# Spreading the final gain row with TensorE, normalising in quarters, and constant products ahead of the last down weights

## The chip, the cores and the metric

The kernel runs on one core of one Trainium2 chip. The metric is device time in microseconds (us) of one execution. The median of three runs of the kernel before is 731.26 us.

## The reference

The model is two layers on one sequence of 256 tokens with 1024 features, all in float32. A layer is a mixer (an mLSTM in layer 0, a sparse attention in layer 1) and then a mixture of experts, each added to the residual `h`. The end is an RMS norm with a gain vector of 1024 numbers.

```python
def rmsnorm(x, g):
    y = xf * lax.rsqrt(jnp.mean(xf * xf, axis=-1, keepdims=True) + RMS_EPS)
    return (y * g.astype(jnp.float32)).astype(x.dtype)

def reference(x, ...):
    h = x
    for layer in range(DEPTH):
        h = h + mixer(rmsnorm(h, ...), ...)          # mLSTM, or sparse attention
        h = h + hier_moe(rmsnorm(h, moe_norm[layer]), ...)
    return rmsnorm(h, final_norm)
```

`hier_moe` has 32 experts of hidden size 256, of which a token uses two. For expert e it computes `silu(x @ w_gate[e]) * (x @ w_up[e])`, weighs it, and multiplies by `w_down[e]` (256 by 1024). All weights of all 32 experts are read from memory in both layers.

## The kernel before

**Tiles.** Tokens lie on 128 partitions in two tiles (t = 0, 1). `h` is one buffer of 128 partitions by 2 tiles by 1024 features. Results of TensorE go to eight banks of 128 by 512 float32. Weights come through a ring of six slots of 2 MB each, filled by DMAs that SyncE (SP) issues in program order on one queue. SP waits for a slot to be used before it loads it again.

**A mixture of experts** (`moe(layer)`, written once for each engine) works on quads of four experts, eight quads a layer. The first turn, the loop and the last turn have two quads each. For each quad TensorE (PE) multiplies the gathered tokens by the gate weights and then by the up weights into bank 4 (L1860). ACT makes the silu (L802), DVE the product (L1246), PE turns it (L1869, L1872) into bank 7, ACT copies bank 7 to SBUF (L804), and PE multiplies by the down weights into banks 5 and 6 (L1903). DVE and ACT copy these to `Y` (L1254, L806), and PE combines `Y` into banks 0 to 3 (L1821), which sum over all quads. The combine of a quad normally waits until the next quad's up products.

**The last quad of a layer** has no next quad. Its down weights are loaded by columns: for b = 0 and then b = 1, two DMAs of 1 MB each bring 512 of the 1024 columns of four experts (L568). PE, in its own program order, does this for each b: wait for that load (`arrived`), eight down products (L1894, two records each in the trace), wait for the copy to `Y`, two combining products (`combine_last`, L1830, again two records each). DVE then adds the two banks of that half to `h` (L1268).

**What follows layer 0** is PE turning `h` (L1969) and the key and value projections (L1631), which start when `h` is whole, and then the attention.

**What follows layer 1** is the end of the kernel. ACT squares the four quarters of `h` (two tiles by two column halves) and sums them (L683). DVE makes the mean square (L952, L953), POOL the power -0.5 (L653). DVE multiplies `h` by this and by the gain, one instruction of 128 by 1024 for each tile (L1546), and SP stores each tile as 512 KB (L642). The gain had been loaded by SP behind all weights of layer 1, as a DMA that reads the 4 KB row once for each of 128 partitions (L639).

**`keep_busy(b, n)`** (L1606) issues n products of a constant 128 by 128 by a constant 128 by 512 into bank b, with nobody reading the result. The kernel before calls it in some places, none of them in the last quad.

The steps of the prediction touch `load_moe` and the stores on SP, `squares` on ACT, the end of `moe` on DVE, and the `else` branch of `turn` on PE.

Of the kernel before, what the change touches and what calls it, by code (L numbers as in the profile page):

```python
# [29 lines left out]
P = 128  # L30
D = 1024
S = 256
T = S // P
# [96 lines left out]
def build(nc, x, mlstm_norm, mlstm_w_in, mlstm_gate_bias, mlstm_head_norm, mlstm_w_out, kv_norm, kv_w,  # L130
# [7 lines left out]
    with ctx:  # L138
# [3 lines left out]
        def sem(name):  # L142
            return ctx.enter_context(nc.semaphore(name))
# [19 lines left out]
        xs = sb("xs", [P, T, KT, P])  # L163
# [147 lines left out]
        ex7 = [cut(512 * i, 512 * i + MAX_EXTRA * NE, ("p (x e) -> p x e", {"e": NE})) for i in range(3)]  # L311
        exr = [sb(f"exr{i}", [P, MAX_EXTRA]) for i in range(5)]

        gfin = xs[:, 0, :, :].rearrange("p k q -> p (k q)")
        res = cut(1024, 3072, ("p (t n) -> p t n", {"t": T}))

        load_in = [sem(f"load_in{i}") for i in range(RING)]
# [9 lines left out]
        diagA_ready, row_done, row_ready, hr_ready, numc_ready = map(sem, ("diagA_ready", "row_done", "row_ready", "hr_ready", "numc_ready"))  # L327
        const_in = sem("const_in")
        small_in = sem("small_in")
        gfin_in = sem("gfin_in")  # L330
        out_done = sem("out_done")
        h_ready = sem("h_ready")
        sq_ready = sem("sq_ready")
# [4 lines left out]
        dve_step = sem("dve_step")  # L338
        act_step = sem("act_step")
        const_ready = sem("const_ready")  # L340
        dve_final = sem("dve_final")
        terms = sem("terms")
        neghalf_ready = sem("neghalf_ready")

# [135 lines left out]
        def _(sp):  # L480
# [28 lines left out]
            def load_moe(layer):  # L509
# [74 lines left out]
                with sp.If(n_top > WIN):  # L584
                    sp.wait_ge(spare_used, 4 * (layer + 1))
                    sp.wait_ge(spare2_used, 4 * (layer + 1))
                    sp.wait_ge(q["table"], 1)

                    def again(j):
                        e = sp.value_load(table[0:1, ds(j + T_XID, 1)], min_val=0, max_val=NE - 1)  # L590
                        for m, w in enumerate((moe_w_gate, moe_w_up)):
                            sp.dma_start(area[:, 2048 * m:2048 * (m + 1)], w[layer, ds(e, 1)].rearrange("o (p k) f -> p (o k f)", k=KT)).then_inc(q["w"], 16)
                        sp.dma_start(x_down, moe_w_down[layer, ds(e, 1)].rearrange("o (p f) d -> p (o f) d", p=P)).then_inc(q["w"], 16)

                    again(0)
                    with sp.Fori(1, MAX_EXTRA) as j:
                        sp.wait_ge(q["down"], j)
                        again(j)
                    sp.wait_ge(q["down"], MAX_EXTRA)
                turn(TURNS - 1, last=True)  # L600

            for half in range(2):
# [32 lines left out]
                        sp.dma_start(columns(n)[r * DH:(r + 1) * DH, a * HG:(a + 1) * HG, :],  # L635
                                     w_nout[r, :, a, :, u * LC:(u + 1) * LC]).then_inc(load_in[n % RING], 16)
            load_moe(1)
            sp.wait_ge(spare_used, 8)
            sp.dma_start(gfin, final_norm.rearrange("(a n) -> a n", a=1).to_broadcast([P, D])).then_inc(gfin_in, 16)  # L639
            for t in range(T):  # L640
                sp.wait_ge(dve_final, t + 1)
                sp.dma_start(out[0, t * P:(t + 1) * P, :], res[:, t, :]).then_inc(out_done, 16)  # L642
            sp.wait_ge(out_done, 32)


        @block.gpsimd
# [24 lines left out]
        def _(act):  # L671
# [262 lines left out]
            hi_all(14)  # L934
            moe(1)
            squares(4, junk[1])


        @block.vector
        def _(dve):  # L940
# [8 lines left out]
            def mean_square(n):  # L949
                dve.wait_ge(sq_ready, T + 2 * T * n)  # L950
                if n:
                    step(dve.tensor_tensor(sq[:, :, 0], sq[:, :, 0], sq[:, :, 1], ALU.add))  # L952
                dve.tensor_scalar(ms[:, :], sq[:, :, 0], 1.0 / D, EPS, ALU.mult, ALU.add).then_inc(ms_ready, 1)  # L953

            def evac_xT(done, gain, b, xt=0):

# [181 lines left out]
            def moe(layer):  # L1138
# [126 lines left out]
                for b in range(2):  # L1265
                    dve.wait_ge(*((comb_done, QUADS * (layer + 1)) if b else (comb_half, layer + 1)))
                    for t in range(T):
                        dve.tensor_tensor(h_cols(t, b), by_k(bank[2 * t + b][:, :]), h_cols(t, b), ALU.add).then_inc(h_ready, 1)  # L1268

            def extras(layer, q, select, shares, scales):  # L1270

# [268 lines left out]
            moe(1)  # L1540

            mean_square(4)
            dve.wait_ge(rstd_ready, 5)
            dve.wait_ge(gfin_in, 16)
            for t in range(T):
                dve.scalar_tensor_tensor(by_k(res[:, t, :]), h[:, t, :, :], rstd[:, t:t + 1], by_k(gfin), ALU.mult, ALU.mult).then_inc(dve_final, 1)  # L1546


        @block.tensor
        def _(pe):  # L1550
# [235 lines left out]
            def moe(layer):  # L1786
# [46 lines left out]
                def turn(i, first=False, last=False):  # L1833
                    for j in range(TURN):
# [48 lines left out]
                        elif ahead:  # L1883
                            w, done = [], used
                            for n in (moe_load(layer, j, 4, first), moe_load(layer, j, 5, first)):
                                arrived(pe, n, i)
                                w += [pair_down(n)[:, r, :, :] for r in range(2)]
                        else:
                            for b in range(2):
                                n = moe_load(layer, j, 4 + b, first)  # L1890
                                arrived(pe, n + LOADS * TURN * (TURNS - 1))
                                for f in range(FT):
                                    for r in range(GROUP):
                                        ins = mm(bank[5 + b][r * WIN:(r + 1) * WIN, :], hidT[:, f, r * WIN:(r + 1) * WIN],  # L1894
                                                 down_columns(n)[:, r, f, :], start=(f == 0), stop=(f == FT - 1))
                                        if f == FT - 1 and r >= 2:
                                            ins.then_inc(used, 1)
                                combine_last(b)
                            break
# [276 lines left out]
```

## Time and profile before

| | |
|---|---|
| three runs, median (lowest to highest) | 731.26 us (729.89 to 732.78) |
| the profiled execution, its own time | 730.49 us |
| its span, first to last instruction | 728.7 us |
| mean granted TensorE clock, share of full | 0.949 |
| PE busy | 620.0 us (85%) |
| DVE busy | 279.3 us (38%) |
| ACT busy | 201.0 us (28%) |
| DMA | 238.73 MB, 327 GB/s read and written over the span |

A busy share is an average over stages with different limits. In both mixtures of experts the DMA engines are busy all the time, in the attention PE is. The full clock (1.0) is 2.4 GHz, half (0.5) is 1.2 GHz, and a value between is a mean over a stretch that has both.

### The profile page before, as it was taken

How to read it: one execution, taken by the hardware profiler on the slowest of the kernel's cores; microseconds unless marked ns; L12 is line 12 of the kernel's file. 1: busy time of each engine (PE TensorE's matmuls, PEld its weight loads, DVE VectorE, ACT ScalarE, POOL GpSimd, SP SyncE). 2: the span in 40 equal slices, each digit the busy share in tenths (PEclk: the TensorE clock that was granted, in tenths of full speed). 3: DMA queues.
4: the chain of work that ended last, by engine and by line, in shares of the span. 5: the costliest groups of instructions: out<-in, count | busy, mean ns of one | idle time of the engine just before them, and what ended most of it. 6: DMA issues, size and time to landing. Idle time of an engine off the chain costs nothing.

```text
span 728.7 us, 12313 instructions
## 1 busy us (share of the span) xinstructions
PE 620.0 (85%) x5156; PEld 415.2 (57%) x5156; DVE 279.3 (38%) x661; ACT 201.0 (28%) x465; POOL 7.9 (1%) x13
## 2 busy tenths in 40 slices
PE   5999999999886785877999999999999878587583
PEld 5987888655552452523788766687655445243240
DVE  4565275722211202102936568864522220211104
ACT  5354453121110100102724349861211110010101
POOL 0000000000000000000001000000000000000000
PEclk8999999999998988979999999999999999897988
DMA  8979249899999999999999634035799999999992
GB/s 299 389 178 408 74 172 412 359 405 422 355 423 423 422 420 420 421 414 386 292 262 253 267 151 198 1 121 212 306 423 365 406 420 423 424 420 420 422 401 114
DMA packets 60371, 238.73 MB, mean 328 GB/s; under 512 B 14233, under 2 KB 18593, under 8 KB 36769
## 3 DMA queue, kind: packets, MB, share of 16 engines
q1 hardware_dynamic: 60320, 238.02, 84.3%
q8 instruction: 37, 0.61, 0.3%
q14 instruction: 14, 0.11, 0.0%
HBM read 236.96 MB, written 1.05 MB: 327 GB/s over the span
## 4 chain that ended last, share of the span: by engine, by line
PE 49%; issue 30%; DMA 14%; DVE 5%; ACT 1%; SPq 1%; DVEq 0%; POOLq 0%; POOL 0%
PE banks L1631 15%; DMA ring<-in_moe_w_gate 10%; PE banks L1860 7%; PE banks L1676 4%; DMA ring<-in_moe_w_up 3%; PE banks L1597 3%; PE banks L1810 3%; PE banks L2094 2%; PE banks L1903 1%; PE banks L1821 1%; PE banks L2110 1%; PE banks L2128 1%; PE banks L1981 1%; DMA ring<-in_mlstm_w_in 1%; DVE ring_r L459 1%
## 5 line engine op out<-in xcount | busy, mean ns | idle before, releaser
L1860 PE MATMUL banks<-ring,xT 128*32 128x256 f32 x1984 | 133.1, 419 | 42.9 <-DMA ring<-in_moe_w_gate 42.5
L1860 PEld LDWEIGHTS banks<-ring,xT 128*32 128x32 f32 x1984 | 72.5, 120 | 100.4 <-issue 58.7
L1201 DVE TENSOR_TENSOR xT<-banks,gains 128x512 f32<-128x512 f32 x16 | 11.1, 691 | 174.7 <-PE banks L1810 174.7
L1810 PEld LDWEIGHTS banks<-area,h 128*128 128x128 f32 x512 | 59.4, 192 | 9.7 <-issue 6.6
L794 ACT ACTIVATE xT<-banks,gains 128x128 f32<-128x128 f32 x64 | 18.2, 368 | 157.7 <-PE banks L1810 157.7
L1810 PE MATMUL banks<-area,h 128*128 128x128 f32 x512 | 60.2, 276 | 1.5 <-DVE area L1193 1.5
L1903 PE MATMUL banks<-ring,area 128*32 128x512 f32 x320 | 44.8, 710 | 16.0 <-DMA ring<-in_moe_w_down 13.3
L1821 PE MATMUL banks<-area 128*128 128x512 f32 x112 | 51.8, 605 | 0.0
L459 DVE TENSOR_TENSOR ring_r<-ring,hi_A 128x1024 fp32r<-128x1024 f32 x32 | 38.8, 1222 | 29.9 <-ACT hi_A L453 29.9
L1631 PE MATMUL banks<-ring_r,xs_wide 128*128 128x512 f32 x128 | 49.9, 390 | 0.0
L453 ACT ACTIVATE hi_A<-ring 128x1024 fp32r<-128x1024 f32 x32 | 33.7, 1056 | 40.2 <-PE banks L1631 22.5
L1246 DVE TENSOR_TENSOR area<-banks,area 128x256 f32<-128x256 f32 x16 | 6.8, 424 | 89.6 <-ACT area L802 89.6
L1903 PEld LDWEIGHTS banks<-ring,area 128*32 128x32 f32 x320 | 13.3, 126 | 40.8 <-issue 39.0
L1821 PEld LDWEIGHTS banks<-area 128*128 128x128 f32 x112 | 20.1, 189 | 25.9 <-issue 25.9
L806 ACT ACTIVATE area<-banks 128x512 f32<-128x512 f32 x16 | 9.6, 597 | 84.5 <-PE banks L1903 71.0
L802 ACT ACTIVATE area<-banks 128x256 f32<-128x256 f32 x16 | 6.1, 383 | 95.0 <-PE banks L1860 95.0
L1631 PE MATMUL banks<-hi_A,xs_wide 128*128 128x512 f32 x80 | 32.1, 401 | 0.0
L459 DVE TENSOR_TENSOR ring_r<-ring,hi_N 128x1024 fp32r<-128x1024 f32 x20 | 24.2, 1220 | 20.3 <-ACT hi_N L453 20.3
L1631 PE MATMUL banks<-hi_A,x_lo_A 128*128 128x512 f32 x80 | 31.2, 390 | 0.0
L453 ACT ACTIVATE hi_N<-ring 128x1024 fp32r<-128x1024 f32 x20 | 20.7, 1055 | 29.2 <-PE banks L1631 28.3
L1631 PEld LDWEIGHTS banks<-ring_r,xs_wide 128*128 128x128 f32 x128 | 24.1, 188 | 4.4
L906 ACT ACTIVATE area<-banks,nmax 128x128 f32<-128x128 f32 (+1 forms) x64 | 26.1, 433 | 1.1 <-DVE nmax L1498 1.0
(302 smaller groups left out, 980.8 us busy)
## 6 DMA issues: line engine op xcount, KB each, us to landing
ring<-in_moe_w_gate SPq DMA_DIRECT2D x32, 2048.0 KB, 18.1
ring<-in_moe_w_up SPq DMA_DIRECT2D x30, 2048.0 KB, 16.9
ring<-in_moe_w_down SPq DMA_DIRECT2D x20, 2048.0 KB, 19.5
ring<-in_mlstm_w_in SPq DMA_DIRECT2D x5, 2048.0 KB, 20.4
area<-in_moe_w_down SPq DMA_DIRECT2D x4, 2048.0 KB, 14.6
ring<-in_moe_w_down SPq DMA_DIRECT2D x8, 1024.0 KB, 19.1
ring<-in_mlstm_w_out SPq DMA_DIRECT2D x2, 2048.0 KB, 13.0
area<-in_moe_w_down SPq DMA_DIRECT2D x4, 1024.0 KB, 10.3
```

The costliest lines, as they stand in the source:

```text
L453: act.activation(hi_of(i)[0][:, ks, :], columns(n)[:, ks, :], ACT.Copy).then_inc(hi_ready, 1)
L459: dve.tensor_tensor(hi_of(i)[1][:, ks, :], columns(n)[:, ks, :], hi_of(i)[0][:, ks, :], ALU.subtract).then_inc(parts_ready, 1)
L794: act.activation(xwin[:, j % 2, k, :], bank[5][:, k * P:(k + 1) * P], ACT.Copy, scale=gains[:, G_MOE + layer, k:k + 1]).then_inc(win_a, 1)
L906: act.activation(PN[:, w % NBUF, c * n:(c + 1) * n], bank[w % 2 * 2 + r][:, b * n:(b + 1) * n], ACT.Exp, bias=nmax[:, w % NBUF, c:c + 1], ...
L1597: ins = mm(bank[b + t][:, :], xp[:, kk, at], w[:, kk, :], start=(k == 0 and m == 0), stop=(k == KT - 1 and m == 2))
L1631: ins = mm(bank[b + t][:, :], xp[:, kk, at], w[:, kk, :], start=(k == 0 and m == 0), stop=(k == KT - 1 and m == 2))
L1676: ins = mm(bank[A_BANK[u] + hd][:, 0:S], w[:, k, at], xp[:, k, :], start=(k == 0 and m == 0), stop=(k == KT - 1 and m == 2))
L1810: ins = mm(bank[5 + k // 4][:, k % 4 * P:(k % 4 + 1) * P], h[:, t, k, :], Sel[:, t, :], start=(t == 0), stop=(t == T - 1))
L1821: ins = mm(bank[2 * t + b][:, :], GT[:, t * P:(t + 1) * P], Y[:, b * 512:(b + 1) * 512], start=start, stop=stop)
L1860: ins = mm(bank[4][r * WIN:(r + 1) * WIN, m * F:(m + 1) * F], xwin[:, j % 2, k, r * WIN:(r + 1) * WIN], w[r][:, k, :], start=(k == 0), sto ...
L1903: ins = mm(bank[5 + b][r * WIN:(r + 1) * WIN, :], hidT[:, f, r * WIN:(r + 1) * WIN], w[r][:, f, b * 512:(b + 1) * 512], start=(f == 0), st ...
L2094: mm(bank[w % 2 * 2 + r][:, 0:2 * n].rearrange("p (b n) -> p b n", b=2), QT[at, a, j, t * P:(t + 1) * P], KTn[at, :, a, 0:n], start=True, ...
```

## The change

There are three edits. First, the gain is loaded as one row of 4 KB to one partition, and SP issues this ahead of the last turn's weights. PE spreads it over the partitions with two products of a one-row `ones` by the row (512 columns each) into banks 4 and 7. Both stand in the last quad of layer 1, after PE's wait for the copy of bank 7 and before the down products. Second, DVE multiplies each quarter of `h` by the gain as the quarter becomes final (`weigh`), into `res`. The last factor is then applied to quarters: DVE those of tile 0, ACT those of tile 1, and SP issues four stores of 256 KB in place of two of 512 KB. Third, in both layers, the last quad's branch has `keep_busy(6, 2 - b)` ahead of the wait for the down weights: two constant products ahead of b = 0 and one ahead of b = 1.

The diff, cut to its core:

```diff
-        gfin = xs[:, 0, :, :].rearrange("p k q -> p (k q)")
+        gfin_row = xs[0:1, 0, :, :].rearrange("p k q -> p (k q)")
+        GFIN_BANK = (4, 7)
...
@@ SP, load_moe @@
                     sp.wait_ge(q["down"], MAX_EXTRA)
+                if layer:
+                    sp.wait_ge(spare_used, 8)
+                    sp.dma_start(gfin_row, final_norm.rearrange("(a n) -> a n", a=1)).then_inc(gfin_in, 16)
                 turn(TURNS - 1, last=True)
@@ SP, end @@
             load_moe(1)
-            sp.wait_ge(spare_used, 8)
-            sp.dma_start(gfin, final_norm.rearrange("(a n) -> a n", a=1).to_broadcast([P, D])).then_inc(gfin_in, 16)
-            for t in range(T):
-                sp.wait_ge(dve_final, t + 1)
-                sp.dma_start(out[0, t * P:(t + 1) * P, :], res[:, t, :]).then_inc(out_done, 16)
-            sp.wait_ge(out_done, 32)
+            for b in range(2):
+                for t in range(T):
+                    sp.wait_ge((dve_final, act_final)[t], b + 1)
+                    cols = slice(b * 512, (b + 1) * 512)
+                    sp.dma_start(out[0, t * P:(t + 1) * P, cols], res[:, t, cols]).then_inc(out_done, 16)
+            sp.wait_ge(out_done, 64)
@@ ACT, end @@
             squares(4, junk[1])
+            act.wait_ge(rstd_ready, 5)
+            for b, n in ((0, 2), (1, 4)):
+                act.wait_ge(weighed, n)
+                cols = res[:, 1, b * 512:(b + 1) * 512]
+                act.activation(cols, cols, ACT.Copy, scale=rstd[:, 1:2]).then_inc(act_final, 1)
@@ DVE @@
+            def weigh(t, b):
+                dve.wait_ge(h_ready, 13 + 2 * b + t)
+                dve.tensor_tensor(by_k(res[:, t, b * 512:(b + 1) * 512]), h_cols(t, b), by_k(bank[GFIN_BANK[b]][:, :]),
+                                  ALU.mult).then_inc(weighed, 1)
...
                     for t in range(T):
                         dve.tensor_tensor(h_cols(t, b), by_k(bank[2 * t + b][:, :]), h_cols(t, b), ALU.add).then_inc(h_ready, 1)
+                    if layer:
+                        dve.wait_ge(gfin_done, b + 1)
+                        for t in range(T if b == 0 else 1):
+                            weigh(t, b)
...
             mean_square(4)
+            weigh(1, 1)
             dve.wait_ge(rstd_ready, 5)
-            dve.wait_ge(gfin_in, 16)
-            for t in range(T):
-                dve.scalar_tensor_tensor(by_k(res[:, t, :]), h[:, t, :, :], rstd[:, t:t + 1], by_k(gfin), ALU.mult, ALU.mult).then_inc(dve_final, 1)
+            dve.wait_ge(weighed, 3)
+            for b in range(2):
+                cols = res[:, 0, b * 512:(b + 1) * 512]
+                dve.tensor_scalar(cols, cols, rstd[:, 0:1], None, ALU.mult).then_inc(dve_final, 1)
@@ PE, last quad @@
                         else:
+                            if layer:
+                                pe.wait_ge(gfin_in, 16)
+                                for b in range(2):
+                                    mm(bank[GFIN_BANK[b]][:, :], ones[0:1, :], gfin_row[:, b * 512:(b + 1) * 512],
+                                       start=True, stop=True).then_inc(gfin_done, 1)
                             for b in range(2):
+                                keep_busy(6, 2 - b)
                                 n = moe_load(layer, j, 4 + b, first)
                                 arrived(pe, n + LOADS * TURN * (TURNS - 1))
```

## Rows read from the trace of the kernel before

**Rows 1.** Stages: us; busy (instructions) of PE, PEld, DVE, ACT, POOL; clock; DMA share; GB/s.

```profile
420.00:480.00 60.00, 57.75 (x506) 40.05 (x505) 45.90 (x132) 46.85 (x171) 0.00 (x0) 1.00 0.28 108
...
600.00:660.00 60.00, 44.20 (x408) 23.50 (x408) 10.02 (x28) 5.43 (x14) 0.00 (x0) 0.89 1.01 421
```

**Rows 2.** Waits of PE, 342 to 500: who waited for whom, us, times, longest.

```profile
PE banks L2110 <- DVE area L1511: 1.4, 2, 0.7
```

**Rows 3.** Timeline, end of layer 0: start, us, instructions, idle before with releaser.

```profile
334.22 1.93 PE L1894 MATMUL banks<-ring,area 128*32 128x512 f32 x16 [0.69 <-ACT area L804]
...
336.99 1.99 PE L1830 MATMUL banks<-area 128*128 128x512 f32 x4 [0.84 <-DVE area L1254]
...
338.90 1.92 PE L1894 MATMUL banks<-ring,area 128*32 128x512 f32 x16
...
343.59 1.29 DVE L1268 TENSOR_TENSOR h<-banks,h 128x512 f32<-128x512 f32 x2 [3.30 <-PE banks L1830]
```

**Rows 4.** Timeline, last quad of layer 1.

```profile
698.97 3.70 PE L1821 MATMUL banks<-area 128*128 128x512 f32 x8
...
702.68 3.66 PE L1860 MATMUL banks<-ring,xT 128*32 128x256 f32 x64
...
708.75 1.92 PE L1894 MATMUL banks<-ring,area 128*32 128x512 f32 x16 [0.69 <-ACT area L804]
...
711.52 1.98 PE L1830 MATMUL banks<-area 128*128 128x512 f32 x4 [0.84 <-DVE area L1254]
...
713.43 1.92 PE L1894 MATMUL banks<-ring,area 128*32 128x512 f32 x16
```

**Rows 5.** Last down loads by landing: two issues of layer 0, then the last of layer 1.

```profile
L568 SPq DMA_DIRECT2D ring<-in_moe_w_down x2: 2694/6130/9565, 315.1 to 324.7; - x2
...
DMA to landing us min/median/max: 14.2/17.6/21.0
...
L568 SPq DMA_DIRECT2D ring<-in_moe_w_down x1: 2837/2837/2837, 698.8 to 698.8; - x1
...
DMA to landing us min/median/max: 14.4/14.4/14.4
```

**Rows 6.** Stages, as rows 1: one of layer 0's last quad, two of layer 1's.

```profile
337.00:338.00 1.00, 1.00 (x3) 0.52 (x4) 0.00 (x0) 0.00 (x0) 0.00 (x0) 1.00 1.05 387
...
690.00:700.00 10.00, 7.28 (x67) 3.73 (x68) 0.00 (x0) 0.00 (x0) 0.00 (x0) 0.66 1.01 422
...
710.00:715.00 5.00, 4.16 (x28) 1.09 (x20) 1.98 (x3) 0.00 (x0) 0.00 (x0) 1.00 0.63 239
```

**Rows 7.** Timeline of PE: one group of three constant products.

```profile
507.45 2.82 PE L1606 MATMUL banks<-const 128*128 128x512 f32 x6
```

**Rows 8.** Timeline of the end, as rows 3.

```profile
718.12 1.29 DVE L1268 TENSOR_TENSOR h<-banks,h 128x512 f32<-128x512 f32 x2 [3.29 <-PE banks L1830]
...
721.59 4.02 DVE L1546 SCALAR_TENSOR_TENSOR area<-h,rstd,xs 128x1024 f32<-128x1024 f32 x2 [0.81 <-POOL rstd L653]
723.68 2.30 SPq L642 DMA_DIRECT2D out_h<-area  x2
```

**Rows 9.** Groups by line and shape: count, busy us, mean ns of one, idle before.

```profile
L1511 DVE TENSOR_SCALAR area<-area,ncoef 128x256 f32<-128x256 f32 x32 | 9.1, 350 | 0.3
L1511 DVE TENSOR_SCALAR area<-area,ncoef 128x128 f32<-128x128 f32 x32 | 7.0, 282 | 0.3
...
L470 ACT ACTIVATE x_hi_out<-xT 128x512 fp32r<-128x512 f32 x4 | 2.5, 625 | 0.5 <-DVE xT L1516 0.5
```

**Rows 10.** The two stores: landing; then one stretch of them, columns as rows 1.

```profile
DMA to landing us min/median/max: 2.6/2.6/2.6
...
725.00:726.00 1.00, 0.00 (x0) 0.00 (x0) 0.61 (x1) 0.00 (x0) 0.00 (x0) 0.50 0.82 332
```

**Rows 11.** The old gain load (its tile by landing).

```profile
L639 SPq DMA_DIRECT2D xs<-in_final_norm x1: 2501/2501/2501, 701.7 to 701.7; - x1
...
DMA to landing us min/median/max: 12.8/12.8/12.8
```

More of the change, by code:

```diff
@@ L329, in build @@
         small_in = sem("small_in")
-        gfin_in = sem("gfin_in")
+        gfin_in, gfin_done, weighed = sem("gfin_in"), sem("gfin_done"), sem("weighed")
         out_done = sem("out_done")
@@ L340, in build @@
         const_ready = sem("const_ready")
-        dve_final = sem("dve_final")
+        dve_final, act_final = sem("dve_final"), sem("act_final")
         terms = sem("terms")
```

## The prediction

> **What bounds the kernel now.** I read the stages first, then the waits, then the timeline of the two places that the change touches. In a mixture of experts the DMA share is 1.01 at 421 GB/s while PE is busy 44 of 60 us; in the attention the DMA share is 0.28 and PE is busy 57.75 of 60 us [rows 1]. The waits of PE between 342 and 500 us are few and end on DVE or ACT, never on a DMA; the largest is 1.4 us in total [rows 2]. So what delays PE at the end of layer 0 is carried through the attention. It then delays the weight stream of layer 1 too, because that stream finds the ring full until PE frees it: this is what the share of 0.28 says.
>
> The question is then whether the last quads have the waits that the constant products are meant for. They hardly have. In both layers the first half's down products are released by ACT's copy, not by their load [rows 3, 4]. The second half's begin 1.91 us after the combine before them (336.99 to 338.90, and 711.52 to 713.43), equal in both layers, and that combine fills this time. Their last load lands at 324.7 + 14.2 = 338.9 in layer 0 and at 698.8 + 14.4 = 713.2 in layer 1 [rows 5], when PE is just done with the combine. Load and PE meet: no hole of more than 0.2 us is there to be filled. The stretch from 708 us on is a chain of PE, a copy, PE, a copy, and what is put into PE's program order there is paid.
>
> **The change, part by part.**
>
> Constant products. In a row, 128 by 512 products cost this: three take 2.82 us, 0.94 each [rows 7]. Better are the rows that include the switch to the down products: two products and the switch take 1.91 us, four take 702.68 - 698.97 = 3.71 us [rows 3, 4], so a further one costs 1.80 / 2 = 0.90.
> - Layer 0, two ahead of b = 0: 1.91 us. One more behind the combine ahead of b = 1: 0.90. Sum 2.8 us.
> - Layer 1, two gain products and two constant ones ahead of b = 0: 3.71 us. One ahead of b = 1: 0.90. Sum 4.6 us.
>
> What stands behind them on PE is the down products, then the combine, and DVE waits for that with the last adds [rows 3]. PE's queue is in order, and the copy of bank 7 has been awaited before them, so they fill neither that gap nor the one between down products and combine (0.84 us). No row shows a product with a one-row weight. It is bounded by the nearest: no more than 0.94, and by half of 0.90 if only one of its two recorded halves were paid. I take the full 0.90, since its 512 columns are those of every row named. The lower end takes 0.9 us off for both. In the Trainium skill, "TensorE: Matmul & The Clock Gate", section "Part 2: What happens when you issue a matmul", the time is that of the streamed columns and the number of rows doesn't matter. That speaks against spreading a row this way, and by it the sum stays as it is; no row here shows a one-row product.
>
> The gain row on SP. The DMA of 4 KB is issued ahead of the last turn's six weight slots and passes them all. Its issue costs SP a fraction of a microsecond, while those loads are issued 14 to 21 us before they land [rows 5]: nothing. PE's wait for it finds it landed. The old broadcast landed at 701.7 + 12.8 = 714.5 us [rows 11], behind the last down load (713.2), so its removal brings no load forward. The wait of DVE for it, which goes, had ended 7 us before it was asked for.
>
> DVE in the combine. Four quarters are multiplied by the gain, by the adds' duration 1.29 / 2 = 0.64 us each [rows 8]. The two of b = 0 lie in DVE's idle 3.29 us before the last adds [rows 8]. The third, behind the last add, ends at 718.12 + 1.29 + 0.64 = 720.05; DVE's next work waits for ACT's squares, and ends in the mean square at 721.59 - 0.81 = 720.8, so some 0.4 us of air is left. The fourth lies beside POOL's power, for which DVE idled 0.81 us. Cost nothing; without that cover each costs 0.64. The two gain products are long done when DVE asks for them.
>
> The last factor. Before, rstd is there at 721.59, the first store is issued at 723.68 and the second at 721.59 + 4.02 = 725.6 [rows 8]; each lands 2.6 us later, so the end is 728.2 [rows 10], and the span ends at 728.7. After, DVE has one instruction of 512 columns. With 128 columns at 0.28 and 256 at 0.35 us [rows 9] this extrapolates to 0.35 + 2 x 0.07 = 0.49 us. ACT has 0.63 [rows 9]. The quarters are done 0.5, 0.65, 1.0 and 1.3 us after rstd, and the four issues go at 722.1 to about 723.1. Then the stores are bound by bytes: 1.05 MB at the 332 GB/s of the stores' fullest microsecond [rows 10] is 3.2 us. The first bytes move some 0.8 us after an issue (524 KB at 332 GB/s is 1.6 of the 2.6 us; the other 1.0 I split into 0.8 before and 0.2 behind). The last lands at 722.1 + 0.8 + 3.2 + 0.2 = 726.3. Saved: 728.2 - 726.3 = 1.9, and with some overlap at a higher rate I take 2.0 us. Lower end 0.9 (the shorter rows of 2 KB move at 250 GB/s), upper 3.1 (the last issue at 723.1 lands in 2.0 us).
> By the Trainium skill, "DMA: Bandwidth & Descriptors", section "Anatomy of one DMA", a transfer costs about 2.0 us and its bytes at 436 GB/s. For 512 KB that is 3.2 us where the row has 2.6, so the row decides; for 256 KB it would be 2.6, the end 723.1 + 2.6 = 725.7 and the saving 2.5.
>
> **Sum** against the profiled execution of 730.49 us (span 728.7): 2.8 + 4.6 - 2.0 = +5.4, so 735.9. That execution lies 0.8 below the median shown, so against the median 731.26 + 5.4 = 736.7. I give 736.5.
>
> **Rivals.**
> - *Layer 0's products are given back.* Something later in the attention or in layer 1's weight stream turns out not to follow PE. Then only +4.6 - 2.0 = 2.6 stays: 733.9. For it: layer 1 is bound by the stream, and the end of a stream need not move with its start. Against: the stream has a share of 0.28 before it, and starts on what PE frees [rows 1, 2]. 10%.
> - *The loads come later than in this trace.* The margin between load and PE is 0.2 us; each microsecond of lateness hides one of PE's before b = 1. If the last loads are 1.5 us late in both layers, about 2 x 1.5 - 0.3 = 2.7 us of the products is hidden, though the time before is then longer too: +2.7, 734.0. Against: the second load lands at the same point of PE's work in both layers. 10%.
> - *The clock, the other side.* PE's clock is half where it has waited: the stage 690 to 700, for 2.7 us of which PE stood still, has 0.66 [rows 6]. If in the timed runs the clock also fell in the gaps of the last quads (0.7 to 0.8 us each), the second half's down products and both combines would cost twice 1.7 to 1.9 us, and products in between would keep it up: 3.6 us or more in each layer, 7.2 or more with both. That pays for the 7.4 us, and with the stores' 2.0 the kernel is 2 to 5 us faster: some 728. It decides from a fallen clock in both layers, or in one from before b = 0 on. The clock gate in the Trainium skill ("TensorE: Matmul & The Clock Gate", section "Part 1: The HAM clock gate (the "warmup" mystery)": throttled by default, released by activity) is what would do it. Against: the granted clock is 1.00 in both last quads [rows 6], 1.92 us for the down products in both is the full clock's time, and three runs lie within 2.9 us. 7%.
> - *The change does less than it says*: products hidden in waits that the trace doesn't name, or stores that save the full 3.1 us, with one-row products at half: 7.4 - 0.9 - 3.1 = +3.4, 734.7. 8%.
>
> **How the numbers follow.** The forecast has 65%. From its bounds: 7.4 - 0.9 - 3.1 to 7.7 - 0.9, or +3.4 to +6.8: 734.7 to 738.1. The range reaches down to take in the first two rivals (less half a microsecond for the medians' own scatter): 733.2 to 738.3, leaving out the clock, and some misses at both ends. Within 0.5% (3.7 us), about what a measurement can tell from no change, lie the first two rivals and a part of the last: 20%. Slower by over 0.5% is the forecast and the rest of the last one: 73%. Faster: 7%.
>
> **What would show it.** In the changed kernel's timeline, the down products of b = 0 begin some 1.9 us (layer 0) and 3.7 us (layer 1) later behind ACT's copy than now, those of b = 1 2.8 and 4.6 us later against the start of the last gate products, and released by no DMA. The two one-row products have the duration of their neighbours. The key products of layer 0's end, the attention and the last gate load of layer 1 all lie 2.8 us later. From the last add to the end is 2 us less. The forecast is wrong if the last gate load keeps its time, if the clock before was lower than 1.00 in the last quads of the timed runs, or if a load releases the down products.

## The result, and the profile after

The changed kernel takes 738.76 us in the median of five runs (737.11 to 739.48), the kernel before 731.62 us in five (729.89 to 732.78). The ratio is 1.0104, with a 95% interval of 1.0078 to 1.0129. So the change makes the kernel 7.1 us slower where 5.4 were forecast (731.26 + 5.4 = 736.7, given as 736.5), and the time lies 0.5 us above the range given. The profiled execution took 739.48 us with a span of 737.4, against 730.49 and 728.7 before: 8.7 us more of span.

The timeline of the changed kernel at the end of layer 0 answers to [rows 3]. Columns are start, us, instructions, and in brackets the idle time before with its releaser.

```profile
333.70 0.60 ACT L808 ACTIVATE area<-banks 128x512 f32<-128x512 f32 x1 [1.27 <-PE banks L1893]
...
334.35 1.98 PE L1627 MATMUL banks<-const 128*128 128x512 f32 x4 [0.69 <-ACT area L808]
...
336.26 1.92 PE L1921 MATMUL banks<-ring,area 128*32 128x512 f32 x16
...
340.85 1.02 PE L1627 MATMUL banks<-const 128*128 128x512 f32 x2
...
341.80 1.92 PE L1921 MATMUL banks<-ring,area 128*32 128x512 f32 x16
...
346.49 1.29 DVE L1283 TENSOR_TENSOR h<-banks,h 128x512 f32<-128x512 f32 x2 [4.15 <-PE banks L1851]
```

The down products start 336.26 - 334.35 = 1.91 us after PE is released, where they were the first thing released before, and no DMA releases them. The difference is the two constant products (L1627) ahead of them. From the start of ACT's copy to that of the last adds it is 346.49 - 333.70 = 12.79 us. Before it was 10.02 (the same copy started at 333.57, the adds at 343.59). That is +2.77, for 2.81 forecast.

The same view of the changed kernel's last quad, which answers to [rows 4, 8]:

```profile
707.15 3.66 PE L1881 MATMUL banks<-ring,xT 128*32 128x256 f32 x64 [0.19 <-DMA ring<-in_moe_w_up]
...
713.24 1.98 PE L1913 MATMUL banks<-xs,const 1*128 1x512 f32 x4 [0.69 <-ACT area L808]
...
715.14 3.06 PE L1627 MATMUL banks<-const 128*128 128x512 f32 x4
...
718.13 2.49 PE L1921 MATMUL banks<-ring,area 128*32 128x512 f32 x16
...
724.24 1.92 PE L1921 MATMUL banks<-ring,area 128*32 128x512 f32 x16
724.70 2.02 DVE L967 TENSOR_TENSOR area<-h,banks 128x512 f32<-128x512 f32 x2
...
728.93 1.29 DVE L1283 TENSOR_TENSOR h<-banks,h 128x512 f32<-128x512 f32 x2 [2.21 <-PE banks L1851]
...
730.14 1.07 DVE L967 TENSOR_TENSOR area<-h,banks 128x512 f32<-128x512 f32 x1
...
731.50 1.07 DVE L967 TENSOR_TENSOR area<-h,banks 128x512 f32<-128x512 f32 x1
731.67 0.70 POOL L657 TENSOR_TENSOR rstd<-ms,neghalf 128x2 f32<-128x2 f32 x1 [219.55 <-DVE ms L962]
732.40 1.33 ACT L945 ACTIVATE area<-area,rstd 128x512 f32<-128x512 f32 x2 [1.21 <-POOL rstd L657]
732.40 0.88 DVE L1567 TENSOR_SCALAR area<-area,rstd 128x512 f32<-128x512 f32 x2
732.92 1.83 SPq L646 DMA_DIRECT2D out_h<-area  x4
```

The one-row gain products (L1913) cost what any products of 512 columns do: 1.9 us to the next start. But the two constant products behind them take 3.06 us, where the same two in layer 0 took 1.98. The first down products take 2.49 us, not 1.92. The stages say why. Columns are the stretch, its us, busy us (instructions) of PE, PEld, DVE, ACT and POOL, the granted clock, the DMA share and GB/s.

```profile
712.00:714.00 2.00, 1.31 (x6) 0.79 (x7) 0.00 (x0) 0.60 (x1) 0.00 (x0) 1.00 1.04 385
714.00:716.00 2.00, 2.00 (x5) 0.67 (x4) 0.00 (x0) 0.00 (x0) 0.00 (x0) 0.98 0.94 349
716.00:718.00 2.00, 2.00 (x3) 0.34 (x1) 0.00 (x0) 0.00 (x0) 0.00 (x0) 0.50 0.24 92
718.00:720.00 2.00, 2.00 (x13) 0.51 (x16) 0.00 (x0) 0.00 (x0) 0.00 (x0) 0.67 0.00 0
720.00:722.00 2.00, 1.15 (x9) 0.30 (x2) 0.69 (x1) 0.00 (x0) 0.00 (x0) 1.00 0.00 0
```

PE is busy without a gap from 713.24 on, and its clock still goes to half, 1.2 GHz, at about 716 us and stays there till past 718. Before, the clock was 1.00 through the last quad [rows 6]. From the last up products to the last adds it is 728.93 - 707.15 = 21.78 us. Before it was 718.12 - 702.68 = 15.44 [rows 4, 8]. That is +6.34: 4.6 by PE's order, as forecast, and 1.7 by the clock.

From the last adds to the span's end it is 737.4 - 728.93 = 8.5 us, before 728.7 - 718.12 = 10.6: 2.1 us saved, 2.0 forecast. The rest of the span's 8.7 us is another fall of the clock, in the attention. First one stretch of the kernel before, then two of the changed kernel:

```profile
368.00:372.00 4.00, 4.00 (x37) 3.29 (x37) 1.88 (x4) 1.06 (x1) 0.00 (x0) 1.00 1.09 348
```

```profile
364.00:368.00 4.00, 4.00 (x35) 3.96 (x34) 3.36 (x4) 0.31 (x2) 0.00 (x0) 0.97 1.10 348
368.00:372.00 4.00, 4.00 (x16) 3.11 (x15) 1.48 (x3) 1.49 (x3) 0.00 (x0) 0.60 1.10 349
```

It follows the 16 small gate products of the attention (128 by 48), and it delays the load of layer 1 that waits for the attention's end (first the kernel before, then the changed one):

```profile
478.39 0.34 SPq L535 DMA_DIRECT2D xs<-in_moe_w_down  x1
```

```profile
482.88 0.34 SPq L536 DMA_DIRECT2D xs<-in_moe_w_down  x1
```

From the last adds of layer 0 to this issue it is 482.88 - 346.49 = 136.39 us, before 478.39 - 343.59 = 134.80: +1.6. From there to the last up products the two profiles agree (224.27 and 224.29 us). So the profile is complete: 2.8 (layer 0) + 1.6 (attention) + 6.3 (last quad) - 2.1 (end) = 8.6, and 0.1 from small shifts elsewhere. The timed medians differ by 7.1. The same sum without the attention's fall is 2.8 + 6.3 - 2.1 = 7.0. That fits, but only one of the five executions has a profile, so how many of them had the attention's fall is not shown.

### The profile page after: what moved, and what is told of

It reads as the page before. It is cut to its first block, busy times and chain, and to the rows that moved or that the text cites. A ratio compares the mean times of both kernels' runs of the same rounds, so it can differ in the third digit from the quotient of the medians.

```text
span 737.4 us, 12355 instructions
## 1 busy us (share of the span) xinstructions
PE 628.6 (85%) x5172; PEld 421.3 (57%) x5172; DVE 280.0 (38%) x665; ACT 202.4 (27%) x467; POOL 7.9 (1%) x13
## 4 chain that ended last, share of the span: by engine, by line
PE 49%; issue 30%; DMA 14%; DVE 5%; ACT 1%; SPq 1%; POOLq 0%; POOL 0%; ACTq 0%; DVEq 0%
PE banks L1652 15%; DMA ring<-in_moe_w_gate 9%; PE banks L1881 7%; PE banks L1697 4%; DMA ring<-in_moe_w_up 3%; PE banks L1618 3%; PE banks L1831 2%; PE banks L2121 2%; PE banks L1930 1%; PE banks L1842 1%; PE banks L2137 1%; PE banks L2155 1%; PE banks L2008 1%; DMA ring<-in_mlstm_w_in 1%; DVE ring_r L460 1%
## 5 line engine op out<-in xcount | busy, mean ns | idle before, releaser
L1930 PE MATMUL banks<-ring,area 128*32 128x512 f32 x320 | 39.8, 641 | 15.5 <-DMA ring<-in_moe_w_down 13.6
```

## The experiments

The first theory was the prediction's, that products are paid in PE's order. The question was what lets the clock fall. The rivals were the one-row products, the constant products, and nothing of the change but its shift of PE's work in time. Each profile gives one measure that the stages elsewhere cannot blur: the time from the last quad's up products to the last adds, 15.44 us before and 21.78 after.

### The new end and the gain products, without constant products

```diff
-                                keep_busy(6, 2 - b)      # from the changed kernel
```

> The changed kernel without the constant products in both layers: the two one-row gain products and the new end stay. The theory that goes by PE's order: the two one-row products ahead of the first half's down products cost 1.9 us, the end gives back 2.1 us, so -0.2 us against before, with layer 0 as before. The theory that one-row products let PE's clock fall right behind them: the granted clock is 0.5 for some 3 us behind them again, and about 1.7 us come on top: +1.5 us. The rival that the constant products, not the one-row ones, brought the fall: clock 1.00 in the whole last quad, -0.2 us.

Measured: 733.46 us against 731.22, ratio 1.0033 (1.0016 to 1.005), which is +2.4 us (+1.2 to +3.7) and leaves out the -0.2 of PE's order alone. In the profile the stretch is 722.52 - 703.50 = 19.02 us, +3.58. Of this 1.9 are the two gain products. The other 1.7 is the clock, which fell again behind them, this time over the first down products:

```profile
709.59 2.00 PE L1913 MATMUL banks<-xs,const 1*128 1x512 f32 x4 [0.69 <-ACT area L808]
711.52 3.54 PE L1920 MATMUL banks<-ring,area 128*32 128x512 f32 x16
```

```profile
709.00:711.00 2.00, 1.41 (x4) 0.66 (x4) 0.00 (x0) 0.54 (x1) 0.00 (x0) 1.00 1.07 392
711.00:714.00 3.00, 3.00 (x14) 0.60 (x16) 0.00 (x0) 0.00 (x0) 0.00 (x0) 0.57 0.50 186
```

The rival that the constant products bring the fall is out. There are none here.

### The constant products alone

```diff
                             for b in range(2):
+                                keep_busy(6, 2 - b)      # to the kernel before
```

> The kernel before with only the constant products added, in both layers: two ahead of b = 0, one ahead of b = 1. By PE's order 2.8 us in each layer, +5.6 us, and nothing is given back. If the clock's fall in the attention, at the small gate products some 20 us behind layer 0's end, comes with the shift of PE against the chip's own time, +5.6 to +7.2; if the constant products in the last quad of layer 1 bring a fall by themselves, +7.3 or more and the clock is 0.5 there. If they fill real waits, +3 or less.

Measured: 737.72 us against 731.22, ratio 1.0087 (1.0061 to 1.0114), +6.4 us. The last quad's stretch is 724.47 - 706.24 = 18.23 us, +2.79 for 2.8 expected, and the clock is 1.00 in all of it. Layer 0 has +2.77. So the constant products cost their full time in both layers. They fill no wait, and they kept up no clock that the kernel before had lost in its own profile. This profile also has the attention's fall (from layer 0's last adds to the last up products it is 706.24 - 345.74 = 360.50 us, before 702.68 - 343.59 = 359.09, and all of the difference lies ahead of the attention's end), which the interval neither asks for nor excludes.

### The gain products in PE's waits

```diff
+                                if layer:                 # behind the down products of each half
+                                    mm(bank[GFIN_BANK[b]][:, :], ones[0:1, :], gfin_row[...], start=True, stop=True)
                                 combine_last(b)
```

There are no constant products in this one.

> The changed kernel without constant products, and with each one-row gain product moved behind the down products of its half, ahead of the wait for the copy to Y. PE stands still there for 0.84 and 0.74 us, so a product of 0.86 us and the switch of tile shape cost some 0.1 to 0.3 us for each half. The end's 2.1 us stay saved: -1.5 to -1.9 us against before, about 730.0. If one-row products let the clock fall, the last combine or the second half's down products are at half clock: +1 us or more on that, so -0.7 or worse. If the saving at the end isn't real: 0.

Measured: 730.14 us against 731.22, ratio 0.9975 (0.9955 to 0.9995): 1.8 us faster than before by the ratio, with an interval that just leaves out no change. The stretch is 717.43 - 701.60 = 15.83 us, only 0.39 more than before:

```profile
707.68 1.92 PE L1917 MATMUL banks<-ring,area 128*32 128x512 f32 x16 [0.69 <-ACT area L808]
709.54 1.12 PE L1922 MATMUL banks<-xs,const 1*128 1x512 f32 x2
710.59 1.98 PE L1851 MATMUL banks<-area 128*128 128x512 f32 x4
```

Down products to combine is 2.91 us here and was 2.77, since the gain product lies where PE waited 0.84 us for DVE's copy. Each one-row product stands alone between products with all rows, and no stage from the last up products to the last add is below 1.00. This is one profile. The end's saving is there: from the last adds to the span's end it is 725.9 - 717.43 = 8.5 us.

### Full-row products in place of the one-row ones

```diff
-        gfin_row = xs[0:1, 0, :, :]...
+        gfin_row = xs[:, 0, :, :]...                       # gain loaded to all 128 partitions
-                                    mm(bank[GFIN_BANK[b]][:, :], ones[0:1, :], gfin_row[...], ...)
+                                    mm(bank[GFIN_BANK[b]][:, :], ident, gfin_row[...], ...)
```

> The changed kernel with its constant products, but the gain comes to all 128 partitions ahead of the last turn's weights (512 KB in place of 4 KB in the weight stream, worth 1.2 us of the stream at 421 GB/s), and the two products that carry it to banks 4 and 7 have a full 128-row weight, the identity. Place, columns and number of the products are the same. If one-row products let the clock fall, the last quad now has clock 1.00 and the last gate products to the last add take 1.7 us less than in the changed kernel; the sum is then +7.1 + 1.2 - 1.7 = +6.6 us against before. If the fall comes from something else in that place, it stays, and the sum is +8.3 us.

Measured: 738.4 us against 731.22, ratio 1.009 (1.0061 to 1.012), +6.6 by the ratio, the figure expected with the clock kept. The interval (+4.5 to +8.8) holds the other theory's +8.3 too, so the profile has to decide. The stretch is 727.77 - 707.84 = 19.93 us: +4.49 for 4.6 by PE's order, against +6.34 with one-row products. Count, place and columns of the products are the same as in the changed kernel, and the clock is full:

```profile
714.00:716.00 2.00, 2.00 (x5) 0.98 (x6) 0.00 (x0) 0.00 (x0) 0.00 (x0) 1.00 1.04 382
716.00:718.00 2.00, 2.00 (x8) 0.54 (x10) 0.00 (x0) 0.00 (x0) 0.00 (x0) 1.00 0.48 182
718.00:720.00 2.00, 1.47 (x16) 0.26 (x8) 0.43 (x1) 0.00 (x0) 0.00 (x0) 1.00 0.00 0
```

The longer load's 1.2 us can't be read from this profile. From the attention's end to the last up products it takes 3.0 us more than before. But five profiles of kernels without that longer load also take 0.9 to 2.4 us more there (225.20 to 226.72 us against 224.29). A single profile's span can thus be 2 us off for reasons that no run here explains, and the comparisons go by stretches.

### Six products of one kind, full rows against one row

Both are the kernel before with six products in layer 1's last quad, ahead of the down products, and nothing else.

```diff
+                            for _ in range(6 * layer):
+                                mm(bank[6][:, :], ones, const[:, 0:512], start=True, stop=True)
or
+                                mm(bank[6][:, :], ones[0:1, :], const[0:1, 0:512], start=True, stop=True)
```

> The kernel before with six constant 128-row products in layer 1's last quad alone, ahead of the down products of b = 0; nothing else changed. By PE's order 6 x 0.9 = +5.4 us against before, clock 1.00 throughout the quad, on both theories.

> As the kernel with six 128-row products, but each with a one-row weight and a one-row moving operand of the same 512 columns. If a one-row product costs as much as a full one and the clock doesn't care: +5.4 us as there. If PE's clock falls behind one-row products: the granted clock goes to 0.5 within the six, the later ones and the down products behind them run at half, 2 to 6 us more than with full rows: +7.5 to +11 us.

Measured: full rows 735.2 us, ratio 1.0061 (1.0037 to 1.0084), +4.5 us by the ratio; one row 741.25 us, ratio 1.0147 (1.0102 to 1.0193), +10.7 us. The before of both is 731.37. All four runs with one row lie between 740.4 and 743.8, all ten with full rows between 733.9 and 738.1. From full rows' profile:

```profile
707.90 5.42 PE L1890 MATMUL banks<-const 128*128 128x512 f32 x12 [0.69 <-ACT area L804]
713.25 1.92 PE L1896 MATMUL banks<-ring,area 128*32 128x512 f32 x16
```

```profile
708.00:710.00 2.00, 2.00 (x5) 0.96 (x6) 0.00 (x0) 0.00 (x0) 0.00 (x0) 1.00 1.06 391
```

and from that with one row, first the timeline, then the stages:

```profile
707.14 8.20 PE L1890 MATMUL banks<-const 1*128 1x512 f32 x12 [0.69 <-ACT area L804]
715.27 3.64 PE L1896 MATMUL banks<-ring,area 128*32 128x512 f32 x16
719.75 3.71 PE L1830 MATMUL banks<-area 128*128 128x512 f32 x4 [0.84 <-DVE area L1254]
723.40 1.92 PE L1896 MATMUL banks<-ring,area 128*32 128x512 f32 x16
```

```profile
707.00:709.00 2.00, 1.86 (x5) 0.88 (x6) 0.00 (x0) 0.09 (x1) 0.00 (x0) 1.00 1.05 387
709.00:711.00 2.00, 2.00 (x5) 0.80 (x4) 0.00 (x0) 0.00 (x0) 0.00 (x0) 0.65 1.00 378
711.00:713.00 2.00, 2.00 (x4) 0.87 (x3) 0.00 (x0) 0.00 (x0) 0.00 (x0) 0.50 0.31 125
```

The stretches are 20.80 us (+5.36, forecast 5.4) and 27.02 us (+11.58). The only difference is how many rows of the array work. With one row PE is 100% busy by the profile, and its clock goes to 1.2 GHz between 709 and 711 us. It stays there through the down products and the first combine, and is full again in time for the second half. The timed runs say the same as the two profiles: no run with one row is as fast as any with full rows. This is the cause of the 1.7 us in the changed kernel: its fall comes behind two such products, comes again without the constant products, and is gone when the same products have full rows.

### The constant products in layer 0 alone

```diff
+                                keep_busy(6, 0 if layer else 2 - b)
```

> The kernel before with the constant products in layer 0 alone. By PE's order +2.8 us. If the attention's clock fall, seen at the small gate products in two of three profiled executions with PE's work 2.8 us later, comes with that shift: up to 1.6 us more, +4.4 us, and a clock of 0.5 around 367 to 371 us. If it was chance: +2.8 on the median, and the fall is in this profile or not. If layer 0's delay were given back later: 0 to +1.

Measured: 733.34 us against 731.37, ratio 1.0025 (0.9999 to 1.005), +2.0 us with 2.8 inside the interval. The profile has +2.76 in layer 0 (345.19 - 332.41 = 12.78), the attention at full clock, and the last quad's 15.45 us unchanged. From the start of layer 0's last copy of bank 7 to the last adds of layer 1 it is 719.92 - 332.41 = 387.51 us, before 718.12 - 333.57 = 384.55, so +3.0. The delay is passed on in full in this profile, and the rival that it is given back, at 0 to +1, is out there, though the interval alone (-0.1 to +3.7) would admit it. The shift of PE's work does not by itself bring the attention's fall: of four profiles with PE 2.8 us later, two have it (the changed kernel and the constants alone) and two do not (this one and the full-row one). None of the seven profiles without a shift there has it either, so that a shift makes it likelier is not excluded.

### What lets the clock fall in the attention

Both are the kernel before with one thing ahead of or beside the small gate products.

```diff
-                    for t in range(T):                     # 16 products of 128 by 48
+                    for t in list(range(T)) * 2:           # made twice
or
+                    keep_busy(3, 4)                        # four of 512 columns ahead
```

> The kernel before, with the 16 small gate products of the attention (128 by 48) made twice, right behind one another. Their row is 3.67 us. If the clock cares nothing for them: +3.7 us, or less by the 0.3 us of the switch. If narrow products, as one-row ones, let PE's clock fall, then the fall seen behind them in two profiles comes here too, is longer, and costs 2 us or more: +5.5 us or more, clock 0.5 behind 366 us.

> The kernel before, with four constant products of 512 columns ahead of the small gate products of the attention. By PE's order +3.5 to 3.6 us. PE's work behind them lies 3.5 us later, as with the doubled small products. If a shift of PE against the chip's time alone brings the fall: as likely here as there, +5 us. If narrow products bring it: clock 1.00 and +3.6 us, or a fall no longer than 3 us in one profile.

Measured: narrow ones twice 738.81 us, ratio 1.01 (1.0067 to 1.0134), +7.3 by the ratio; wide ones 734.86 us, ratio 1.0056 (1.0032 to 1.0081), +4.1. The before of both is 730.85. Both shift the work behind them by about 3.6 us at full clock. With the narrow ones doubled the timeline and stages are

```profile
359.83 8.62 PE L1992 MATMUL banks<-w_ngate,xT 128*128 128x48 f32 x64
```

```profile
359.00:364.00 5.00, 5.00 (x43) 4.83 (x42) 3.94 (x5) 0.82 (x1) 0.00 (x0) 1.00 1.10 349
364.00:368.00 4.00, 4.00 (x27) 4.00 (x27) 0.00 (x0) 0.00 (x0) 0.00 (x0) 0.68 1.10 349
368.00:372.00 4.00, 4.00 (x14) 3.31 (x14) 0.96 (x2) 1.25 (x3) 0.00 (x0) 0.50 1.11 308
```

where twice 3.67 us at full clock would be 7.3; with the wide ones the clock is 1.00 over the same stretch. From layer 0's last adds to the attention's end the narrow ones add 6.8 us and the wide ones 3.4. So narrow products, too, let the clock fall while the profile shows PE as busy. But here busy is not streaming. A record of 512 columns takes 5.42 / 12 = 0.45 us in the profile with six full-row products, so by its columns the row of 16 (32 records of 48) would take 32 x 0.45 x 48 / 512 = 1.4 us of its 3.67. That is an estimate; the stages show the weight loads (PEld) as busy as PE there, 4.00 of 4 us. The kernel before has these products too, so the clock might fall there without the change; that is argued, and no profile of it shows it.

The wide one's profile brought something that was not looked for. Its last quad is that of the kernel before, with no product added, and the clock fell there:

```profile
712.00:714.00 2.00, 1.09 (x8) 0.64 (x12) 0.17 (x1) 0.60 (x1) 0.00 (x0) 1.00 1.05 389
714.00:720.00 6.00, 5.18 (x19) 1.52 (x12) 0.69 (x1) 0.00 (x0) 0.00 (x0) 0.54 0.58 222
```

The stretch took 725.84 - 707.55 = 18.29 us, +2.85, so the fall that the prediction's third rival supposes does occur, though its cause here stays open. It is one profile of six in which nothing is added to PE's work in that quad; the other five have 15.44 or 15.45 us. How often it happens, and how often constant products prevent it, was not measured. It does not pay for them: the constant products alone make the kernel slower by 4.5 us or more. It also means that one profile with a fall could be chance. For the one-row products it is three profiles of three in which they stand in a row, and the timed runs agree; for full rows it is none of three.

### The new end without any work on PE

```diff
-        gfin_row, its products and keep_busy               # from the changed kernel
+            sp.dma_start(gfin, final_norm....to_broadcast([P, D]))   # as before, behind all weights
+                dve.tensor_tensor(res quarter, h_cols(t, b), by_k(gfin[:, b * 512:(b + 1) * 512]), ALU.mult)
```

> The changed kernel's end (each quarter of h multiplied by the gain early, four stores, tile 1 on ACT) with the gain as before: read once for each partition by a DMA behind all weights, which landed at 714.5 us, ahead of the first add's end. No product is added to PE, no constant ones either. DVE's early products read it from SBUF. The end gives 2.1 us back and PE pays nothing: -2.1 us, about 729. If the saving hangs on what PE does: 0. If the early products, now with two SBUF inputs, delay the last adds or the squares: -1 or worse.

Measured: 730.33 us against 731.37, ratio 0.9993 (0.9966 to 1.0019): no difference that can be told, where the expectation was -2.1. The last quad is back at 15.45 us. But from the last adds to the factor's first use it is 723.31 - 719.07 = 4.24 us, before 721.59 - 718.12 = 3.47. The cause stands in the timeline:

```profile
721.64 1.07 DVE L966 TENSOR_TENSOR area<-h,xs 128x512 f32<-128x512 f32 x1
721.81 1.47 POOL L656 TENSOR_TENSOR rstd<-ms,neghalf 128x2 f32<-128x2 f32 x1 [215.01 <-DVE ms L961]
```

POOL's power over two numbers a partition takes 1.47 us, not 0.70, and ends 0.6 us after DVE's product. The saving in this profile is then 2.1 - 0.8 = 1.3 us, which the interval holds. In the changed kernel DVE's product in the same place reads one input from a bank, and POOL takes 0.70.

```diff
-            weigh(1, 1)                                    # beside POOL's power
+            dve.scalar_tensor_tensor(res quarter (1, 1), h_cols(1, 1), rstd[:, 1:2], gfin..., ALU.mult, ALU.mult)
+            (ACT takes quarter (0, 1) in its place)
```

> The kernel with the gain by DMA and the early products, with the fourth quarter's early product taken from beside POOL's power: DVE makes it behind rstd in one instruction with the last factor (1.03 us), and ACT takes the second quarter of tile 0 in its place. In the run before this one POOL's power took 1.47 us beside DVE's product with two SBUF inputs, 0.70 us where one input was a bank. If that is the cause, POOL is back at 0.70, rstd comes 0.77 us earlier, the stores stay bound by bytes, and the sum against before is -2.1 us (in the profile: 7.1 us from the last add's end of before to 5.0). If POOL's 1.47 us was chance or has another cause, 1.47 stays and the sum is -1.3.

Measured: 729.58 us against 730.85, ratio 0.9977 (0.9954 to 1.0), -1.7 by the ratio. POOL is back:

```profile
721.37 0.70 POOL L656 TENSOR_TENSOR rstd<-ms,neghalf 128x2 f32<-128x2 f32 x1 [214.76 <-DVE ms L961]
...
722.50 1.14 DVE L1564 SCALAR_TENSOR_TENSOR area<-h,rstd,xs 128x512 f32<-128x512 f32 x1
```

and from the last adds to the factor it is 3.47 us, to the span's end 727.1 - 718.63 = 8.5, as in the changed kernel. The Trainium skill, "SBUF — State Buffer", section "Who interferes with whom", has the reason as a rule: DVE and POOL share one pair of ports, and an instruction of DVE with two SBUF inputs excludes one of POOL that reads SBUF while it runs. The three timelines agree (1.47 us with two SBUF inputs beside it, 0.70 with one, 0.70 with nothing), though the 1.47 is one instruction in one profile, and the timed runs of the two kernels do not tell them apart. Two kernels have the end's saving without PE's price: this one, and that with the gain products in PE's waits. Both are clearly faster than the changed kernel. Against the kernel before, the gain products in PE's waits are 1.8 us faster with an interval below 1, and this one 1.7 us with an interval that reaches 1.0, so its gain is likely and not shown. Which of the two is better is not settled.

## Why the prediction was right and where it was wrong

- *What bounds the last quads.* Right in the profiles. In both layers the down products are released by PE's order and ACT's copy; the loads had landed.
- *Constant products, 2.8 us in layer 0 and the last quad's 4.6 us.* Right. The profiles have 2.77 in layer 0. In the last quad they have 2.79 for its constants alone, 4.49 for full-row gain products with the constants, and 5.36 for six full-row products, for 5.4 by the same price.
- *One-row products.* The price of the product itself was right (1.9 us for two), and the lower bound of half price was not needed. The step that failed is behind it: the sum took PE's clock as 1.00 for all that follows, because it was so in [rows 6]. What PE did before the fall was two one-row products, and the clock went to 0.5 behind them. The missing term is +1.7 us, and 5.4 + 1.7 = 7.1 is the difference that the medians show. I had looked at the clock only as something that standing still takes away and any product gives back.
- *The rival on the clock.* It was put on the wrong side. A fall does occur in an unchanged last quad (one profile), but the one-row products that the change adds there pull the clock down rather than up. In the Trainium skill, "TensorE: Matmul & The Clock Gate", section "Part 1: The HAM clock gate (the "warmup" mystery)", the gate is set by how busy PE has been recently. The traces agree for standing still ([rows 6], 690 to 700). For the rest the measurements go beyond the busy share that a profile shows: at 100% the clock went down with one row and with 48 columns, and stayed up with 128 rows by 512 columns.
- *Layer 0's delay is passed on.* Right: in the profile with layer 0's constants alone, the load that waits for the attention's end is issued at 479.97, 147.56 us behind the start of layer 0's last copy of bank 7; before it was 478.39 - 333.57 = 144.82, so +2.7. The rival that it is given back fell.
- *The loads come later than in the trace.* Not seen in any profile: no load released a down product.
- *The early products of DVE.* The cost of nothing was right, the duration wrong. I took the adds' 0.64 us where the row of the old last factor (4.02 us for two of 1024 columns, [rows 8]) was nearer: it is 1.07. The third one ends at 731.21, and DVE's next step starts at 731.23. The 0.4 us of air that I counted was 0.02.
- *The end.* 2.1 us saved for 2.0. The stores land in 2.1 to 2.7 us. The lower end of this term took 250 GB/s for the shorter rows, for which no row was given; the four stores moved 387 and 375 GB/s in their two full microseconds (734 to 736). The fit in the Trainium skill, "DMA: Bandwidth & Descriptors", section "Anatomy of one DMA", that the prediction put beside the rows is stated there for transfers that GpSimd issues, and these are SyncE's; its estimate of 2.6 us for 256 KB lies within what landed.
- *The gain row on SP, the removed broadcast.* Right: neither moved anything.
- *The range.* Its upper end, 738.3, comes from the bounds of the products and stores (738.1) and next to nothing more. It had no term for the clock on the slow side, and the time lies 0.5 us above it.

## What to carry to other kernels

Ahead of filling a wait, look at who ends it: both waits here had been ended by PE's own order, so each product put in was paid in full, in layer 0 as in the last quad. A product with one row or few columns was no filler for TensorE here. One-row products take their columns' time, and several in a row brought the clock to half for the full products behind them; one at a time between full products, in a wait for another engine, it cost 0.1 to 0.3 us. The broadcast of the gain by DMA, which lands in time, cost no engine anything, but look at POOL before DVE is given two SBUF inputs beside it.

## What the runs showed of the hardware that was not expected

- Six products of 128 by 512 with 128 rows took 5.42 us at clock 1.00. Six with one row took 8.20 us, with the clock at 0.65 in the third and fourth microsecond and 0.50 behind, PE busy throughout by the profile. The full products behind them ran at half until some 16 us after the first one-row product (3.64 and 3.71 us for 1.92 and 1.98).
- 32 products of 128 by 48 in a row took 8.62 us where twice the row of 16 is 7.3, with the clock at 0.5 from about 366 to past 371 us.
- The clock can fall in the last quad with the same instructions as before (0.54 from 714 to 720 us in one profile, 1.00 in five others). It may be part of why single runs of the kernel before lie between 728.4 and 736.3 us in the two later sets; no profile of that kernel shows it.
- The stretch from the attention's end to the last up products, in which layer 1's weights stream, took 224.1 to 226.7 us in twelve profiles of kernels that load the same weights there.
- POOL's power of 128 by 2 took 1.47 us beside an instruction of DVE with two SBUF inputs (one profile), and 0.70 beside one with an SBUF and a bank input (four profiles).
